# Decoder step: the two state-space heads of a pair multiplied by turns in one side step

**Trace summary.** One profiled execution on the slowest core, in us unless ns is written; L12 is line 12 of the kernel. 1 busy time (PEld: TensorE's weight loads), 2 busy tenths in 40 slices (PEclk: granted clock), 3 DMA queues, 4 the chain that ended last, 5 costly groups with the idle time before them and its releaser, 6 DMA issues.

```text
span 3288.5 us, 59783 instructions
## 1 busy us (share of the span) xinstructions
PE 3188.0 (97%) x24637; PEld 3007.0 (91%) x24637; DVE 1989.8 (61%) x2557; ACT 1679.0 (51%) x1778; POOL 125.1 (4%) x222
## 2 busy tenths in 40 slices
PE   7999999998999999999899999999998999999997
PEld 7989888998999999999898777778998999999997
DVE  4454433577565566666767666666676556556566
ACT  3435555545454545444555555566445455455444
POOL 1010100000000000000000111000000000000000
PEclk9999999998999999999999999999999999999998
DMA  6555555553544445545455555555443444446442
GB/s 249 181 206 186 203 180 200 206 180 112 191 166 191 167 191 199 183 164 179 156 220 184 191 192 198 189 186 184 170 189 125 191 172 185 179 178 202 177 181 90
DMA packets 94087, 598.01 MB, mean 182 GB/s; under 512 B 11072, under 2 KB 11088, under 8 KB 32752
## 3 DMA queue, kind: packets, MB, share of 16 engines
q1 hardware_dynamic: 68256, 498.17, 41.2%
q0 software_dynamic: 25680, 97.69, 8.8%
HBM read 558.66 MB, written 37.15 MB: 181 GB/s over the span
## 4 chain that ended last, share of the span: by engine, by line
PE 93%; DVE 5%; ACT 1%; issue 1%; DMA 1%; DVEq 0%; POOL 0%; ACTq 0%; POOLq 0%; SPq 0%
PE acc L625 28%; PE acc L626 27%; PE acc L627 27%; PE aux L2348 2%; PE aux L2369 1%; DVE lo L558 1%; PE aux L2199 1%; PE aux L2185 1%; PE aux L2120 1%; PE aux L2022 1%; PE aux L2338 1%; DVE x L1728 1%; DVE xl L1734 1%; PE aux L2370 0%; DVE x L1718 0%
## 5 line engine op out<-in xcount | busy, mean ns | idle before, releaser
L625 PE MATMUL acc<-xh,hi 128*128 128x264 f32 x7552 | 2194.4, 291 | 74.3 <-DVE lo L558 38.6
L626 PE MATMUL acc<-xl,hi 128*128 128x264 f32 x7552 | 2151.6, 285 | 0.0
L627 PE MATMUL acc<-xh,lo 128*128 128x264 f32 x7552 | 2143.5, 284 | 0.0
L625 PEld LDWEIGHTS acc<-xh,hi 128*128 128x128 f32 x7552 | 1427.6, 189 | 141.0 <-issue 85.1
L626 PEld LDWEIGHTS acc<-xl,hi 128*128 128x128 f32 x7552 | 1428.6, 189 | 1.6
L627 PEld LDWEIGHTS acc<-xh,lo 128*128 128x128 f32 x7552 | 1425.2, 189 | 0.0
L558 DVE TENSOR_TENSOR lo<-raw,hi 128x2048 fp32r<-128x2048 f32 x473 | 1076.8, 2287 | 406.5 <-ACT hi L548 406.4
L548 ACT ACTIVATE hi<-raw 128x2048 fp32r<-128x2048 f32 x473 | 896.7, 1907 | 544.4 <-PE acc L627 317.9
L547 ACT ACTIVATE xh<-pj 128x1056 fp32r<-128x1056 f32 x144 | 156.0, 1084 | 356.7 <-PE acc L627 283.0
L555 DVE TENSOR_TENSOR xl<-pj,xh 128x1056 fp32r<-128x1056 f32 x144 | 180.8, 1255 | 247.2 <-ACT hi L548 243.5
L1443 DVE SCALAR_TENSOR_TENSOR stage<-acc,par,stage 128x255 f32<-128x255 f32 x352 | 168.9, 480 | 24.9 <-DVE stage L1443 24.4
(11 more groups left out here) (274 smaller groups left out, 1749.2 us busy)
## 6 DMA issues: line engine op xcount, KB each, us to landing
raw<-in_w SPq DMA_DIRECT2D x473, 1024.0 KB, 4.9
x<-in_ssm POOLq DMA_DIRECT2D x32, 512.0 KB, 3.9
out_ssms<-x POOLq DMA_DIRECT2D x32, 512.0 KB, 3.8
x<-in_ret POOLq DMA_DIRECT2D x16, 512.0 KB, 4.6
out_rets<-x POOLq DMA_DIRECT2D x16, 512.0 KB, 3.6
x<-in_ck POOLq DMA_DIRECT2D x16, 512.0 KB, 3.8
x<-in_cv POOLq DMA_DIRECT2D x16, 512.0 KB, 3.8
pj<-cumd POOLq DMA_DIRECT2D x32, 256.0 KB, 5.0
```

What stands on the lines that cost most here:

```text
L625: pe.matmul(out, hi[:, s, w], xh[:, a, :], start=kc == 0 and k == 0, stop=False)
L626: pe.matmul(out, hi[:, s, w], xl[:, a, :], start=False, stop=False)
L627: m = pe.matmul(out, lo[:, r, w], xh[:, a, :], start=False, stop=kc == ph.kc - 1 and k == CK - 1)
```

**Starting point.**

| what | value |
|---|---|
| median of 3 runs | 3289.89 us (3289.17 to 3290.8) |
| profiled execution, its own time | 3290.35 us |
| its span in the trace | 3288.5 us |
| TensorE matmul busy (PE) | 3188.0 us, 97% |
| VectorE busy (DVE) | 1989.8 us, 61% |
| ScalarE busy (ACT) | 1679.0 us, 51% |
| chain that ended last, PE | 93% |
| granted TensorE clock, mean | 0.99 of full speed |

**Computes.**

```python
cum = jnp.cumsum(dtc * a, axis=2)
seg = cum[:, :, :, None] - cum[:, :, None, :]
decay = jnp.exp(jnp.where(causal, seg, -jnp.inf))
cb = jnp.einsum('bcigs,bcjgs->bcijg', cc, bc)
w = cb[..., None] * decay * dtc[:, :, None]
y = jnp.einsum('bcijge,bcjgep->bcigep', w, xf)
...
y = y + d_skip.astype(jnp.float32)[:, :, None] * xf
```

**Modification.** Two heads of a pair no longer have a step each (`HEAD_AT`, eight steps of a group). They share one (`PAIR_AT`, four steps), in which TensorE issues the first matmul of the even head, the first of the odd head, the second of the even head and the second of the odd head. The decays start 6 and 4 steps ahead of it, the weights 3 and 2. One semaphore for each pair (`pair_heads`) replaces one for each head.

```diff
-HEAD_AT = (1, 4, 6, 9, 11, 14, 16, 19)
+PAIR_AT = (4, 9, 14, 19)
+DECAY_AT = [PAIR_AT[k // 2] - 6 + 2 * (k % 2) for k in range(8)]
+WEIGHT_AT = [PAIR_AT[k // 2] - 3 + k % 2 for k in range(8)]
...
-                        if r == HEAD_AT[k] - 4 and 0 <= g < G:
+                        if r == DECAY_AT[k] and 0 <= g < G:
                             head_decay(g, k)
-                        if r == HEAD_AT[k] - 4 + TURNS and -1 <= g < G - 1:
+                        if r == DECAY_AT[k] + TURNS and -1 <= g < G - 1:
                             head_decay(g + 1, k)
...
                 if h >= 2:
-                    dve.wait_ge(R["head_y"], h - 1)
+                    dve.wait_ge(R["pair_heads"], h // 2)
                 tt(wsb[h % 2], esb[h % 2], cbm, ALU.mult).then_inc(R["head_w"], 1)
...
-                dve.wait_ge(R["head_y"], 2 * n + 2)
+                dve.wait_ge(R["pair_heads"], n + 1)
...
-                        if r == HEAD_AT[k] - 2 and 0 <= g < G:
+                        if r == WEIGHT_AT[k] and 0 <= g < G:
                             weights(g, k)
-                        if r == HEAD_AT[k] - 2 + TURNS and -1 <= g < G - 1:
-                            weights(g + 1, k)
...
-                        if r == HEAD_AT[2 * p + 1] and 0 <= g < G:
+                        if r == PAIR_AT[p] and 0 <= g < G:
                             pair_out(g, p)
...
-            def head_out(g, k):
-                h = 8 * g + k
-                p = h // 2
-                if p >= 1 and h % 2 == 0:
-                    pe.wait_ge(R["pair_y"], p)
+            def pair_heads(g, p):
+                n = 4 * g + p
+                pe.wait_ge(R["pair_y"], n)
                 pe.wait_ge(R["misc_free"], MISC["xt", 2 * g + 1] + 1)
-                pe.wait_ge(R["head_w"], h + 1)
-                o, w = k * HD, wsb[h % 2]
-                y = banks_y[(h % 2) * HD:(h % 2) * HD + HD, :]
-                mm(y[:, 0:SEQ], xdt[:, 0, o:o + HD], w[:, 0:SEQ], start=True, stop=False)
-                mm(y[:, P:SEQ], xdt[:, 1, o:o + HD], w[:, 256:384], start=False, stop=True).then_inc(R["head_y"], 1)
+                pe.wait_ge(R["head_w"], 2 * n + 2)
+                o = 2 * p * HD
+                y = [banks_y[e * HD:e * HD + HD, :] for e in range(2)]
+                for e in range(2):
+                    mm(y[e][:, 0:SEQ], xdt[:, 0, o + e * HD:o + e * HD + HD], wsb[e][:, 0:SEQ], start=True, stop=False)
+                for e in range(2):
+                    m = mm(y[e][:, P:SEQ], xdt[:, 1, o + e * HD:o + e * HD + HD], wsb[e][:, 256:384],
+                           start=False, stop=True)
+                m.then_inc(R["pair_heads"], 1)
...
-                        if r == HEAD_AT[b]:
-                            head_out(g, b)
+                    for p in range(4):
+                        if r == PAIR_AT[p]:
+                            pair_heads(g, p)
```

More of the change, by code:

```diff
@@ L321 @@
     "state_read", "spread", "ys_copied", "ys_skip", "xdt_hi", "xdt_lo", "xdr_zero", "cz_zero", "cz_set",
-    "head_gap", "head_e", "head_w", "head_y", "pair_y", "ssmp_out", "misc_full", "misc_free",
+    "head_gap", "head_e", "head_w", "pair_heads", "pair_y", "ssmp_out", "misc_full", "misc_free",
     "z_gated", "z_sq", "z_half", "z_inv", "z_normed",
```

**After the run.** Change in run time: -0.98%.

| | before | after |
|---|---|---|
| median | 3290.35 us (4 runs) | 3257.62 us (4 runs, 3256.69 to 3259.45) |
| profiled execution, its own time | 3290.35 us | 3259.45 us |
| its span in the trace | 3288.5 us | 3257.7 us |
| TensorE busy (PE) | 3188.0 us | 3157.9 us |

The ratio is 0.9902, with a 95% interval of 0.9885 to 0.9919: 32.7 us faster.

The account below looks back on a forecast made before the run. The prediction took TensorE to bound the stage: 3290 - 10.5 (interruptions) - 14 (overlap) = 3266 us, or 3279 without overlap. With 1 us left for waits it forecast 3267 us, 8 times in 10 between 3260 and 3282.

Parts of the forecast that it names:

- TensorE bounds the stage: In the stage holding these heads, TensorE is busy 564.7 of 570 us at full clock, so its savings shorten the run.
- leaving the projection and coming back costs 0.33 us: On TensorE around each head: 0.33 of its 0.99 us, now paid once per pair, 32 times, 10.5 us saved.
- 0.43 us of a pair would be hidden: Odd head's passes run beside later passes of the even head, in issue order: 14 us saved in all.
- The 60% given to the overlap: Chance that a pair's matmuls writing different column halves run side by side: 3266 us with it, 3279 us without.
- waits would cost about 1 us: TensorE's waits stay small: second weights keep two steps of lead, the bank has five steps to be emptied; 1 us allowed.
- The way to a slower end: Both heads' weights come late, 0.9 us at each of 32 pairs, 29 us: 3308 us without overlap; slower given 0.04.

**Why the prediction was wrong: the overlap came, but was sized too small.**

The main cause of the gain: two heads that write different halves of the array's columns run side by side in full, so the second head of each pair costs TensorE next to nothing (1.00 us for a pair, 0.99 us for a single head before). With both heads written into the same half, all else on TensorE as in the change (the odd head's result is not taken out of the bank then), the kernel took 3278.27 us; with different halves it took 3257.62 us as changed, and 3258.13 us timed on the same chip with the heads issued one after the other. That is 20 of the 32.7 us. Another 10 us is the interruption of the projection, of which each pair now has one instead of two.

- That TensorE bounds the stage, so that its savings shorten the run: right. Its matmul time fell by 3188.0 - 3157.9 = 30.1 us, and the span by 30.8 us.
- That leaving the projection and coming back costs 0.33 us, paid once for a pair instead of twice (10.5 us): right. A pair in one step with both heads in the same half, so that nothing runs side by side, costs 1.64 us, two single heads 2 x 0.99 = 1.98 us: 0.34 us saved, 32 times, 10.9 us. By the runs it is 9.95 us: 3288.22 us with a step for each head and early weights, 3278.27 us with both heads in one step in the same half.
- That 0.43 us of a pair would be hidden (run beside other passes of the pair), because the passes, two for each matmul, go in issue order and the odd head's first pass can start no sooner than the even head's second: this is the step that failed. Measured is 1.64 - 1.00 = 0.64 us, 32 times 20.5 us where 14 were forecast. Each pass of the odd head ran beside the same pass of the even one. Even when the program issued the even head's two matmuls first, the odd head's first was not held back behind them: all long passes of the pair started before any short one, and the kernel took 3258.13 us. The term was built from an assumption on order that no row of the kernel before could show.
- The 60% given to the overlap left only two cases, 3266 us with it and 3279 us without. The third case, full overlap, was missing, although the same pass times give it: 2 x 0.22 + 2 x 0.11 = 0.66 us of a pair, and 3290 - 10.5 - 21 = 3258.5 us, below the range's end of 3260. It is what was measured.
- That waits would cost about 1 us: slightly off. The waits for a head's weights went from 3.2 us to none, and all waits of TensorE from 78.8 to 78.0 us. One reading behind this step was wrong: the bank of results had two steps to be emptied before, not three, as from the odd head's step 4 of a group to the next even head's step 6; it has five now. With early weights and a step for each head the kernel took 3288.22 us against 3290.99 before, a difference that its interval doesn't clear of noise.
- The way to a slower end, both heads' weights late at every pair: it did not happen; the trace of the changed kernel has no wait for them.

With the measured terms the sum is 3290.4 - 10.9 - 20.5 - 0.8 = 3258.2 us, against 3257.62 us.

The Trainium skill ("TensorE: Matmul & The Clock Gate", Part 3) says that small matmuls in different column groups run concurrently. The trace agrees: eight passes of a pair in the 0.65 and 0.39 us that four passes of a head took (0.65 and 0.38). The same part of the Trainium skill says that matmuls start and end strictly in program order. The run with the heads issued one after the other differs from that: there the odd head's first matmul started ahead of the even head's second, which the program issues before it (all four long passes started before the first short one, 0.48 us into the pair), and the measurement decides.

**What to carry to other kernels.**

Where matmuls of 64 columns stand alone among other work, look for a partner that writes the other 64 partitions, and issue both in one visit of the engine: here the partner was all but free (1.00 us for two, 0.99 us for one), and one interruption of about 0.33 us was saved besides. Put both into the same half and only the interruption is saved, which is a third of the gain. When an overlap can't be read from the trace, price the full overlap as a case of its own before settling on one that rests on an order of issue.

**What the runs showed of the hardware that was not expected.**

- The order in which the program issues the four matmuls of a pair doesn't matter: even, odd, even, odd took 3257.62 us and even, even, odd, odd 3258.13 us, with the same pattern of long passes ahead of short ones in both traces.
- A pair's short passes start 0.48 us after its first long one, and those of a single head did too, so the neighbour slows neither. Each head reads its own weights and its own inputs from memory, and nothing was lost to that here.
